# The gates' products of a streaming encoder's input projection: weight parts side by side in one stationary operand, and another engine for the adds of squares

### What is the reference?

```python
xn = rms_norm(x, p['norm1_w'])
aq, ak, av, mq, mk, mv, mo, mi, mf = split_in(xn @ p['w_in'])
gates = (jnp.concatenate([mi, mf], axis=-1) + p['b_gates']).astype(jnp.float32)
```

### What does the change do?

The gates' weight matrix is padded from 40 to 64 columns. Of each k, ScalarE writes the 64 rounded columns and VectorE the 64 leftover columns next to each other in `w_hi`, as one stationary operand of 128 columns. One pass over `x_hi` then gives the product of both parts, rows 0 to 63 and 64 to 127 of the output, and a second pass of the first 64 columns over `x_lo` adds the third product to rows 0 to 63: four matmuls for each k where there were six. In the last k the two passes change places, so that the wider one closes the accumulation. `gates_out` copies rows 64 to 103 and adds rows 0 to 39 to the copy. The adds of the squares go from VectorE to GpSimd, in the same order, each waiting for the square and for the add before.

```diff
+            for k in range(1, KT):
+                pool.wait_ge(x_sq, k + 1)
+                if k > 1:
+                    pool.wait_ge(x_sum, k - 1)
+                nc.gpsimd.tensor_tensor(x_stage[:, 0, :], x_stage[:, 0, :], x_stage[:, k, :], ALU.add).then_inc(x_sum, 1)
...
-                    for t, m in ((0, GATE_W), (1, P)):
-                        out, s = wide_bank(t) if t else gate_bank(), AT[t, q]
-                        for n_, (w, x) in enumerate(((w_hi, x_hi), (w_hi, x_lo), (w_lo, x_hi))):
...
+                    s = AT[0, q]
+                    passes = ((P, x_hi), (GATE_COLS, x_lo))
+                    for n_, (m, x) in enumerate(passes if k < KT - 1 else passes[::-1]):
+                        for half in range(2):
+                            last = nc.tensor.matmul(gate_bank()[0:m, half, :], w_hi[:, s % 4, i * P:i * P + m],
+                                                    x[:, k, half * HB:(half + 1) * HB],
+                                                    start=k == 0 and n_ == 0, stop=k == KT - 1 and n_ == 1)
...
+                if ORDER[s][0] == 0:
+                    src = raw_quarter(s)[:, 0:4 * GATE_COLS].rearrange("p (k m) -> p k m", k=4)
+                    nc.scalar.activation(gate_parts(s, 0), src, ACT.Copy).then_inc(hi_ready, 1)
...
+                    nc.vector.tensor_tensor(gate_parts(s, 1), src, gate_parts(s, 0).bitcast(f32), ALU.subtract
+                                            ).then_inc(lo_ready, 1)
...
-                nc.vector.tensor_copy(two(gate_raw), gate_bank()).then_inc(wide_taken, 1)
+                link(nc.vector.tensor_copy(two(gate_raw), gate_bank()[GATE_COLS:GATE_COLS + GATE_W]))
+                nc.vector.tensor_tensor(two(gate_raw), gate_bank()[0:GATE_W], two(gate_raw), ALU.add).then_inc(wide_taken, 1)
...
-                if k > 1:
-                    add_squares(k - 1)
             split(8)
             own_scale()
-            add_squares(KT - 1)
             split(9)
```

More of the change, by code:

```diff
@@ L227 @@
 GATE_W = GATE_F + HEADS
+GATE_COLS = 64
 G_G, G_WS, G_M, G_MM = 0, 32, 64, 96
@@ L391, in wide_bank, with gate_parts @@
             return psum[:, 2 * (t % 2):2 * (t % 2) + 2, 0:HB]
+        def gate_parts(s, part):
+            return w_hi[:, s % 4, :].rearrange("p (k a m) -> p k a m", k=4, a=2)[:, :, part, :]
         def one_bank(t):
@@ L396, in gate_bank @@
         def gate_bank():
-            return psum[0:GATE_W, 5:7, 0:HB]
+            return psum[:, 5:7, 0:HB]
         def own(h, n):
@@ L538, in load_quarter @@
                 if t == 0:
-                    sp.dma_start(raw_quarter(s)[:, 0:4 * GATE_W], wgate[q]).then_inc(quarter_loaded[QUARTER_SLOT[s] // 2], 16)
+                    sp.dma_start(raw_quarter(s)[:, 0:4 * GATE_COLS], wgate[q]).then_inc(quarter_loaded[QUARTER_SLOT[s] // 2], 16)
                 else:
@@ L682, in first_quarter @@
                     pe.wait_ge(x_lo_ready, k + 1)
-                    for t, m in ((0, GATE_W), (1, P)):
-                        out, s = wide_bank(t) if t else gate_bank(), AT[t, q]
-                        for n_, (w, x) in enumerate(((w_hi, x_hi), (w_hi, x_lo), (w_lo, x_hi))):
[L686 to L691, removed]
+                    s = AT[0, q]
[5 more added lines that the diff above has]
+                                                    start=k == 0 and n_ == 0, stop=k == KT - 1 and n_ == 1)
+                    if i == 3:
+                        last.then_inc(quarter_done, 1)
+                    s = AT[1, q]
+                    for n_, (w, x) in enumerate(((w_hi, x_hi), (w_hi, x_lo), (w_lo, x_hi))):
+                        for half in range(2):
+                            last = nc.tensor.matmul(wide_bank(1)[:, half, :], w[:, s % 4, i * P:(i + 1) * P],
+                                                    x[:, k, half * HB:(half + 1) * HB],
+                                                    start=k == 0 and n_ == 0, stop=k == KT - 1 and n_ == 2)
+                    if i == 3:
+                        last.then_inc(quarter_done, 1)
             def wide_quarter(t, u, q):
@@ L1081, in split @@
                     act.wait_ge(quarter_done, s - 3)
-                n_ = QUARTER if ORDER[s][0] else 4 * GATE_W
-                nc.scalar.activation(w_hi[:, s % 4, 0:n_], raw_quarter(s)[:, 0:n_], ACT.Copy).then_inc(hi_ready, 1)
+                if ORDER[s][0] == 0:
+                    src = raw_quarter(s)[:, 0:4 * GATE_COLS].rearrange("p (k m) -> p k m", k=4)
+                    nc.scalar.activation(gate_parts(s, 0), src, ACT.Copy).then_inc(hi_ready, 1)
+                    return
+                nc.scalar.activation(w_hi[:, s % 4, :], raw_quarter(s), ACT.Copy).then_inc(hi_ready, 1)
             def rsqrt(parts, count, done):
@@ L1434, in split @@
                 dve.wait_ge(hi_ready, s + 1)
-                n_ = QUARTER if ORDER[s][0] else 4 * GATE_W
-                nc.vector.tensor_tensor(w_lo[:, s % 4, 0:n_], raw_quarter(s)[:, 0:n_],
-                                        w_hi[:, s % 4, 0:n_].bitcast(f32), ALU.subtract).then_inc(lo_ready, 1)
+                if ORDER[s][0] == 0:
+                    src = raw_quarter(s)[:, 0:4 * GATE_COLS].rearrange("p (k m) -> p k m", k=4)
+                    nc.vector.tensor_tensor(gate_parts(s, 1), src, gate_parts(s, 0).bitcast(f32), ALU.subtract
+                                            ).then_inc(lo_ready, 1)
+                    return
+                nc.vector.tensor_tensor(w_lo[:, s % 4, :], raw_quarter(s), w_hi[:, s % 4, :].bitcast(f32), ALU.subtract
+                                        ).then_inc(lo_ready, 1)
             def gates_out():
                 dve.wait_ge(quarter_done, done(0))
-                nc.vector.tensor_copy(two(gate_raw), gate_bank()).then_inc(wide_taken, 1)
+                link(nc.vector.tensor_copy(two(gate_raw), gate_bank()[GATE_COLS:GATE_COLS + GATE_W]))
+                nc.vector.tensor_tensor(two(gate_raw), gate_bank()[0:GATE_W], two(gate_raw), ALU.add).then_inc(wide_taken, 1)
                 dve.wait_ge(wide_taken, 1)
@@ L1983 @@
             res[QP:Q] = xs[QS * c:QS * c + QS]
-        gate = np.zeros((D_MODEL, GATE_W), dt)
+        gate = np.zeros((D_MODEL, GATE_COLS), dt)
         gate[:, 0:HEADS] = w_gate[:, 0, hs]
-        gate[:, GATE_F:] = w_gate[:, 1, hs]
-        wgate = gate.reshape(4, 4, P, GATE_W).transpose(0, 2, 1, 3).reshape(4, P, 4 * GATE_W)
+        gate[:, GATE_F:GATE_W] = w_gate[:, 1, hs]
+        wgate = gate.reshape(4, 4, P, GATE_COLS).transpose(0, 2, 1, 3).reshape(4, P, 4 * GATE_COLS)
         wproj = np.zeros((PER_HEAD * HEADS, P, TILE), dt)
```

5 lines of the change are left out of this document (removed).

### What does the profiler show before the change?

The page is one execution under the profiler, slowest core; times in us unless marked ns, Lnnn a source line. Parts: engine busy times, 40 slices in busy tenths (PEclk is TensorE's granted clock), DMA queues, the critical chain, the costliest instruction groups (busy, mean ns, idle before and its releaser), DMA issues.

```text
span 968.0 us, 12222 instructions; the slowest of 8 cores (963.6 to 968.0 us)
## 1 busy us (share of the span) xinstructions
PE 948.6 (98%) x4577; PEld 729.0 (75%) x4577; DVE 697.3 (72%) x1071; ACT 573.6 (59%) x876; POOL 21.6 (2%) x54
## 2 busy tenths in 40 slices
PE   6999999999999999999999998999999999999997
PEld 5987788777778888888888666667667676666665
DVE  6987754676576554545456469888888888888886
ACT  7756645446445343434344367777777777777765
POOL 1010200000000000000000000000000000000000
PEclk9999999999999999999999998999999999999999
DMA  9887762756655233606289999999999999999994
GB/s 270 261 236 216 174 166 77 155 154 150 163 154 150 87 79 94 172 9 175 50 264 343 343 302 339 340 345 335 340 345 343 328 345 344 335 336 342 346 336 129
DMA packets 58523, 229.22 MB, mean 237 GB/s; under 512 B 6992, under 2 KB 7632, under 8 KB 39040
## 3 DMA queue, kind: packets, MB, share of 16 engines
q1 hardware_dynamic: 56928, 224.55, 72.2%
q0 software_dynamic: 1248, 3.67, 2.8%
q10 hardware_dynamic: 288, 0.22, 0.1%
HBM read 227.05 MB, written 1.37 MB: 236 GB/s over the span
## 4 chain that ended last, share of the span: by engine, by line
PE 90%; DMA 4%; DVE 4%; ACT 1%; issue 0%; POOL 0%; SPq 0%; ACTq 0%; DVEq 0%
PE psum L942 36%; PE psum L705 31%; PE psum L723 6%; DMA raw_x<-in_mlp 4%; PE psum L708 3%; PE psum L687 3%; PE psum L925 1%; PE psum L896 1%; DVE w_lo L1822 1%; PE psum L814 1%; PE psum L812 1%; PE psum L796 1%; PE psum L794 1%; DVE w_lo L1436 1%; PE psum L803 1%; ACT w_hi L1083 1%
## 5 line engine op out<-in xcount | busy, mean ns | idle before, releaser
L705 PE MATMUL psum<-x_parts,w_hi 128*128 128x512 f32 x896 | 280.0, 394 | 0.2 <-DVE k_T L1576 0.2
L1083 ACT ACTIVATE w_hi<-raw_a 128x512 fp32r<-128x512 f32 (+1 forms) x228 | 140.7, 625 | 203.3 <-PE psum L705 166.5
L1436 DVE TENSOR_TENSOR w_lo<-raw_a,w_hi 128x512 fp32r<-128x512 f32 (+1 forms) x228 | 153.8, 684 | 138.5 <-ACT w_hi L1083 138.0
L705 PEld LDWEIGHTS psum<-x_parts,w_hi 128*128 128x128 f32 x896 | 165.8, 188 | 33.2 <-DVE k_T L1576 0.4
L705 PE MATMUL psum<-x_parts,w_lo 128*128 128x512 f32 x448 | 175.0, 391 | 0.0
L705 PEld LDWEIGHTS psum<-x_parts,w_lo 128*128 128x128 f32 x448 | 84.1, 188 | 18.2
L942 PE MATMUL psum<-b_first,mix_hi 128*96 128x512 f32 x224 | 71.2, 399 | 0.0
L1822 DVE TENSOR_TENSOR b_first<-raw_x,b_first 128x1024 fp32r<-128x1024 f32 x47 | 57.3, 1220 | 0.1
L942 PE MATMUL psum<-b_first,hid_hi 128*96 128x512 f32 x168 | 52.4, 393 | 0.0
L1341 ACT ACTIVATE b_first<-raw_x 128x1024 fp32r<-128x1024 f32 x47 | 49.5, 1053 | 2.6 <-PE psum L942 2.6
L942 PEld LDWEIGHTS psum<-b_first,mix_hi 128*96 128x96 f32 x224 | 36.4, 163 | 16.2 <-issue 0.4
(11 more groups left out here) (360 smaller groups left out, 1866.3 us busy)
## 6 DMA issues: line engine op xcount, KB each, us to landing
raw_a<-in_proj SPq DMA_DIRECT2D x224, 256.0 KB, 4.7
raw_x<-in_mlp SPq DMA_DIRECT2D x52, 1024.0 KB, 22.1
raw_a<-in_mlp SPq DMA_DIRECT2D x34, 1024.0 KB, 22.6
raw_n<-in_mlp SPq DMA_DIRECT2D x16, 1024.0 KB, 23.4
raw_m<-in_mlp SPq DMA_DIRECT2D x9, 1024.0 KB, 22.1
raw_a<-in_core SPq DMA_DIRECT2D x8, 1024.0 KB, 8.9
raw_x<-in_core SPq DMA_DIRECT2D x8, 1024.0 KB, 9.7
raw_g<-in_mlp SPq DMA_DIRECT2D x8, 1024.0 KB, 23.2
```

Of the source, the lines that this page charges most:

```text
L705: last = nc.tensor.matmul(one_bank(u), stationary, x[:, k, 0:SEQ], start=start, stop=stop)
L1083: nc.scalar.activation(w_hi[:, s % 4, 0:n_], raw_quarter(s)[:, 0:n_], ACT.Copy).then_inc(hi_ready, 1)
L1436: nc.vector.tensor_tensor(w_lo[:, s % 4, 0:n_], raw_quarter(s)[:, 0:n_], w_hi[:, s % 4, 0:n_].bitcast(f32), ALU.subtract).then_inc(lo_read ...
```

### What were the times without the change?

| | |
|---|---|
| median of 3 runs | 968.86 us |
| profiled execution | 969.81 us |
| its span on the slowest core (7) | 968.0 us |
| spans of the other cores | 963.6 to 966.9 us |
| TensorE busy on core 7 | 948.6 us |
| VectorE, ScalarE, GpSimd busy | 697.3, 573.6, 21.6 us |

### What was predicted before the run?

The stage was taken as bound by TensorE's products and, hardly less, by VectorE; VectorE and GpSimd taking turns added 5.5 us to 969.81, giving 975.3, by the median 974.4; own range 971 to 979, whole range 965.3 to 979.5.

### What happened to the run time?

The edit cost 0.96% of the run time.

The changed kernel takes 979.22 us (median of 4 runs, 976.79 to 979.54) beside 969.39 for the kernel before (4 runs, 968.35 to 970.12): a ratio of 1.0096, with an interval from 1.0084 to 1.0108. It is slower by 0.96%, some 9.3 us (the two medians lie 9.8 apart). In some executions of these kernels the cores of one die show a lower granted clock and the time is longer; medians and ratios in this document are of the executions without that. The profiled execution took 976.79 us and is the lowest of the four; its slowest core is core 1, with a span of 975.0 us.

The account below looks back on a forecast made before the run.

Parts of the forecast that it names:

- operations that read two: In the gates' stage, VectorE operations reading two SBUF tensors take turns with GpSimd's adds: 5.5 us later, chance 0.58.

### What carries over to other kernels?

Before work moves to an idle engine, ask whether it will hold the busy one: here both read SBUF, and an add of 1.39 us on GpSimd replaced one of 0.67 on VectorE and held VectorE nearly all the while. Where two engines are both busy through a whole stage (23.00 of 23.00 us each), relieving one gains only up to the other; and an operation is cheap only if nobody on any engine waits for it, so every wait on its semaphore belongs in the sum. Work put off in a stage that is full has to be paid behind it: five adds late cost what they gained, and what went to an engine that was idle there, ScalarE's copy, stayed gained.

### What was unexpected of the hardware?

A VectorE operation with a single SBUF tensor was held as well: the `TENSOR_SCALAR` of 8 x 576 took 1.57 us beside an add, 0.51 without. The forecast had priced only operations that read two. With one operand in PSUM and one in SBUF four operations were free of it (0.94 and 0.95). And an add on GpSimd costs 2.1 times its copy (1.39 and 0.66).
